# Depthwise convolutions in two tap chains over 1024 columns, issued by the free convolution buffer, with the channel norm between query units

### Which function is being tuned?

```python
h = rmsnorm(x, norm_g)
z = h @ w_in     # columns: u_a | gate_a | glu_val | glu_gate | gate_b | q | gate_c
...
# head group B: Conformer convolution module
a = glu_val * jax.nn.sigmoid(glu_gate)
ext = jnp.concatenate([state, a], axis=1)                 # 30 rows of state ahead
y = depthwise_conv(ext, w_dw) + b_dw                      # 31 taps, 1536 channels
y = layernorm(y, ln_g, ln_b)                              # over the 1536 channels
o_b = (jax.nn.silu(y) @ w_pw) * jax.nn.silu(gate_b)
...
y = x + concat(o_a, o_b, o_c) @ w_out                     # then a final RMSNorm
```

### What does the change do?

- Each tap is one operation over 1024 columns. Even taps add up in YB, odd taps in a new buffer ACC, and one addition merges them. ACC takes the place of the last of the six weight slots once the first loads are used; five stay.
- YB has nine positions. The first three outputs are stored to the output array y in device memory as soon as they are done, and are loaded back into other space after the units of group A; the norm's outputs LNX are placed anew to fit.
- The pairs gg, vv are no longer at fixed places: a pair is issued when the plan says that its EA buffer is free (the convolution two before it is done), and otherwise memory projections (two at a time, with one unit of group A), units of group A, and then query units fill in. The sixth pair waits until the memory projections are through.
- The statistics are emitted 12 us of planned time behind the last convolution, and the norm becomes background work of VectorE, the three stored outputs last; the last query unit is behind it.
- The planned fixed cost of VectorE's operations falls from 0.13 to 0.09 us.

```diff
         slots = [at("slot", o + 4096 * i, [2048], BF16) for i in range(NSLOT)]
+        ACC, ACCb = at("ACC", o + 4096 * (NSLOT - 1), [NPR], F32)
...
+        POS = [9, 10, 11, 3, 4, 5, 6, 7, 8, 0, 1, 2]
+
+        def y_tile(j, p):
+            oo = R_YB + 4352 * p
+            return (raw("YB", oo, [W], F32)[0],
+                    [S.buf("YB%d_0" % j, [(oo, oo + 2048)]), S.buf("YB%d_1" % j, [(oo + 2048, oo + 4096)]),
+                     S.buf("YB%d_2" % j, [(oo + 4096, oo + 4352)])])
+
         for j in range(12):
-            oo = R_YB + 4352 * j
-            YB.append(raw("YB", oo, [W], F32)[0])
-            YBb.append([S.buf("YB%d_0" % j, [(oo, oo + 2048)]), S.buf("YB%d_1" % j, [(oo + 2048, oo + 4096)]),
-                        S.buf("YB%d_2" % j, [(oo + 4096, oo + 4352)])])
+            t, tb = y_tile(j, j % 9)
+            YB.append(t)
+            YBb.append(tb)
+        YF3 = [y_tile(j, 9 + j) for j in range(3)]
...
-        LNX = [at("LNX", R_SS + 2176 * j, [W], BF16) for j in range(12)]
+        LNX = [at("LNX", R_SS + 2176 * POS[j], [W], BF16) for j in range(12)]
...
         def w_release(s):
             if recording:
                 return
-            free_slots.append(s)
+            if s < NSLOT - 1:
+                free_slots.append(s)
             w_fill()
 
...
         def stt(out, a, s, b, op0, op1, r, w, n, wa=()):
             S.op("dve", lambda e: e.scalar_tensor_tensor(out=out, in0=a, scalar=s, in1=b, op0=op0, op1=op1), r=r, w=w, wa=wa,
-                 t=n / 960 + 0.13)
+                 t=n / 960 + 0.09)
 
...
         def conv_gen(j):
             b = j % 2
             wc = C_WDW + j * 31
+            ya, yab = YB[j][:, 0:NPR], YBb[j][0:2]
             for k in range(31):
-                for h in range(2):
-                    o_ = YB[j][:, h * 512:(h + 1) * 512]
-                    i_ = EA[b][:, 2 + k + h * 512:2 + k + h * 512 + 512]
-                    if k == 0:
-                        ts(o_, i_, col(wc), col(C_BDW + j), ALU.mult, ALU.add, [EAb[b][0], CSb], [YBb[j][h]], 400)
-                    else:
-                        stt(o_, i_, col(wc + k), o_, ALU.mult, ALU.add, [EAb[b][0], CSb, YBb[j][h]], [YBb[j][h]], 512)
+                i_ = EA[b][:, 2 + k:2 + k + NPR]
+                o_, ob = (ya, yab) if k % 2 == 0 else (ACC[:], [ACCb])
+                if k == 0:
+                    ts(o_, i_, col(wc), col(C_BDW + j), ALU.mult, ALU.add, [EAb[b][0], CSb], ob, 800)
+                elif k == 1:
+                    ts(o_, i_, col(wc + k), None, ALU.mult, None, [EAb[b][0], CSb], ob, 800)
+                else:
+                    stt(o_, i_, col(wc + k), o_, ALU.mult, ALU.add, [EAb[b][0], CSb] + ob, ob, NPR)
                 yield
+            tt(ya, ya, ACC[:], ALU.add, yab + [ACCb], yab, NPR)
+            yield
             sq_half(j, 0)
...
             sq_half(j, 1)
             sq_add(j, 1)
+            if j < 3:
+                S.dma("sp", lambda e: e.dma_start(out=y_d[128 * j:128 * j + 128, 0:W], in_=YB[j][:]), r=YBb[j], w=[spb[j]])
             yield
+
+        spb = [S.buf("sp%d" % j) for j in range(3)]
 
...
-        na, nk = 1, 0
-        for j in range(9):
-            a_end = round(24 * (j + 1) / 9)
-            al = a_units[na:a_end]
-            na = a_end
-            kl = kv_units[round(12 * j / 5):round(12 * (j + 1) / 5)] if j < 5 else []
-            main = [] if j == 0 else [("gg", j), ("vv", j)]
-            seq = []
-            rest = al
-            for x in range(max(len(main), len(rest), len(kl))):
-                for lst in (main, rest, kl):
-                    if x < len(lst):
-                        seq.append(lst[x])
-            for kind, i in seq:
-                run_unit(kind, i)
-        flush_mix()
-        for j in (9, 10):
-            run_unit("gg", j)
-            run_unit("vv", j)
-
         def q_unit(c):
...
-        q_unit(0)
-        run_unit("gg", 11)
-        run_unit("vv", 11)
-        for c in range(1, 5):
-            q_unit(c)
-        bg_need("conv11")
-
...
-        act(RS[:], RS[:], AF.Sqrt, [RSb], [RSb], W, scale=1.0, bias=EPS)
-        S.op("dve", lambda e: e.reciprocal(out=RS[:], in_=RS[:]), r=[RSb], w=[RSb], t=1.3)
-        for j in range(12):
-            tt(YB[j][:], YB[j][:], MU[:], ALU.subtract, YBb[j] + [MUb], YBb[j], W)
-            tt(YB[j][:], YB[j][:], RS[:], ALU.mult, YBb[j] + [RSb], YBb[j], W)
-            act(LNX[j][0][:], YB[j][:], AF.Silu, YBb[j] + [CSb], [LNX[j][1]], W, scale=col(C_LNG + j), bias=col(C_LNB + j))
-        for c in range(5, 8):
-            q_unit(c)
+        def pair(j):
+            run_unit("gg", j)
+            run_unit("vv", j)
+
+        def idle(j):
+            return j < 2 or "conv%d" % (j - 2) in done
+
+        def stats():
...
+        def ln_gen(js, first):
+            if first:
+                act(RS[:], RS[:], AF.Sqrt, [RSb], [RSb], W, scale=1.0, bias=EPS)
+                S.op("dve", lambda e: e.reciprocal(out=RS[:], in_=RS[:]), r=[RSb], w=[RSb], t=7.0)
+                yield
+            for j in js:
+                y, yb = YF3[j] if j < 3 else (YB[j], YBb[j])
+                tt(y[:], y[:], MU[:], ALU.subtract, yb + [MUb], yb, W)
+                tt(y[:], y[:], RS[:], ALU.mult, yb + [RSb], yb, W)
+                act(LNX[j][0][:], y[:], AF.Silu, yb + [CSb], [LNX[j][1]], W, scale=col(C_LNG + j), bias=col(C_LNB + j))
+                yield
+
+        al = collections.deque(a_units[1:])
+        kl = collections.deque(kv_units)
+        ql = collections.deque(range(8))
+        j = 1
+        ready = None
+        back = False
+        while j < 12 or al or kl or ql:
+            if ready is None and "conv11" in done:
+                ready = S.t["dve"] + 12
+            if ready is not None and S.t["pe"] >= ready:
+                ready = 1e9
+                stats()
+                bg.append(("ln0", ln_gen((9, 10, 11, 3, 4, 5, 6, 7, 8), True)))
+            if j < 12 and idle(j) and not (j == 5 and kl):
+                pair(j)
+                j += 1
+            elif kl:
+                for _ in range(2):
+                    if kl:
+                        run_unit(*kl.popleft())
+                if al:
+                    run_unit(*al.popleft())
+            elif al:
+                run_unit(*al.popleft())
+            else:
+                if not back:
+                    back = True
+                    flush_mix()
+                    for i in range(3):
+                        S.dma("sp", lambda e, i=i: e.dma_start(out=YF3[i][0][:], in_=y_d[128 * i:128 * i + 128, 0:W]), r=[spb[i]], w=YF3[i][1])
+                    bg.append(("ln1", ln_gen((0, 1, 2), False)))
+                if j < 12:
+                    bg_need("conv%d" % (j - 2))
+                    continue
+                if ql[0] == 7:
+                    bg_need("ln1")
+                run_unit("q", ql.popleft())
+        assert ready == 1e9
+        bg_need("ln1")
```

More of the change, by code:

```diff
@@ L31 @@
 TOP = 229344
+TRACE = False
 class Buf:
@@ L366, in tt @@
         def tt(out, a, b, op, r, w, n, wa=()):
-            S.op("dve", lambda e: e.tensor_tensor(out=out, in0=a, in1=b, op=op), r=r, w=w, wa=wa, t=n / 960 + 0.13)
+            S.op("dve", lambda e: e.tensor_tensor(out=out, in0=a, in1=b, op=op), r=r, w=w, wa=wa, t=n / 960 + 0.09)
         def ts(out, a, s1, s2, op0, op1, r, w, n, wa=()):
             if s2 is None:
-                S.op("dve", lambda e: e.tensor_scalar(out=out, in0=a, scalar1=s1, scalar2=None, op0=op0), r=r, w=w, wa=wa, t=n / 960 + 0.13)
+                S.op("dve", lambda e: e.tensor_scalar(out=out, in0=a, scalar1=s1, scalar2=None, op0=op0), r=r, w=w, wa=wa, t=n / 960 + 0.09)
             else:
                 S.op("dve", lambda e: e.tensor_scalar(out=out, in0=a, scalar1=s1, scalar2=s2, op0=op0, op1=op1), r=r, w=w, wa=wa,
-                     t=n / 960 + 0.13)
+                     t=n / 960 + 0.09)
         def stt(out, a, s, b, op0, op1, r, w, n, wa=()):
             S.op("dve", lambda e: e.scalar_tensor_tensor(out=out, in0=a, scalar=s, in1=b, op0=op0, op1=op1), r=r, w=w, wa=wa,
-                 t=n / 960 + 0.13)
+                 t=n / 960 + 0.09)
         bg = collections.deque()
@@ L690, in run_unit @@
         def run_unit(kind, i):
+            if TRACE:
+                print("%8.1f dve %8.1f bg %d  %s %d" % (S.t["pe"], S.t["dve"], len(bg), kind, i))
             if kind == "u":
@@ L705, in run_unit @@
                 flush_mix()
+            elif kind == "q":
+                q_unit(i)
             elif kind == "vv":
@@ new lines, in idle @@
+        def idle(j):
+            return j < 2 or "conv%d" % (j - 2) in done
+        def stats():
+            zz = []
+            for src, sbs in ((SS, [SSb]), (QS, QSb)):
+                z, s = pz(), ps()
+                zz.append((z, s))
+                acopy(HI[:], src[:], sbs, [HIb], W)
+                tt(LO[:], src[:], HI[:], ALU.subtract, sbs + [HIb], [LOb], W)
+                for part, pb in ((HI, HIb), (LO, LOb)):
```

(9 more changed lines are left out.)

### What did one profiled run look like?

The page is one execution under the profiler, slowest core; times in us unless marked ns, Lnnn a source line. Parts: engine busy times, 40 slices in busy tenths (PEclk is TensorE's granted clock), DMA queues, the critical chain, the costliest instruction groups (busy, mean ns, idle before and its releaser), DMA issues.

```text
span 2058.6 us, 29518 instructions; the slowest of 8 cores (2049.6 to 2058.6 us)
## 1 busy us (share of the span) xinstructions
PE 1872.5 (91%) x11592; PEld 943.0 (46%) x11592; DVE 957.1 (46%) x1331; ACT 338.7 (16%) x605; POOL 142.6 (7%) x270
## 2 busy tenths in 40 slices
PE   2769999999999999999579999989989999999697
PEld 1435555565544554444235445444444444444243
DVE  4545696691996989799970111120000010101244
ACT  4531110111101100100141332331000010101010
POOL 0000010011100000000001111100010000000000
PEclk9989999999999999999789999999999999999899
DMA  8755667587754454444226888635469367755787
GB/s 237 218 133 95 107 108 126 103 138 120 124 93 74 83 93 73 74 82 78 42 41 108 140 140 138 103 70 87 83 113 212 97 153 149 154 114 132 202 288 242
DMA packets 76297, 255.84 MB, mean 124 GB/s; under 512 B 11552, under 2 KB 17824, under 8 KB 68384
## 3 DMA queue, kind: packets, MB, share of 16 engines
q0 software_dynamic: 39328, 153.76, 46.1%
q1 hardware_dynamic: 36832, 100.19, 15.6%
HBM read 368.89 MB, written 38.78 MB: 198 GB/s over the span
## 4 chain that ended last, share of the span: by engine, by line
PE 80%; DVE 7%; issue 6%; DMA 4%; ACT 3%; DVEq 0%; ACTq 0%; SPq 0%
PE pz L355 70%; PE ps L355 10%; DMA wo<-w_out 2%; DVE YB L367 1%; DMA XT<-x 1%; DVE YB L377 1%; DVE HT L435 1%; ACT pz L361 1%; ACT L361 1%; ACT XN L416 1%; DVE SQ L367 0%; DVE YB L488 0%; DVE CCB L367 0%; ACT XN L411 0%; PE ps L433 0%
## 5 line engine op out<-in xcount | busy, mean ns | idle before, releaser
L355 PE MATMUL pz<-HT,slot 128*128 128x512 bf16 x4864 | 1151.8, 382 | 6.3 <-DVE CCB L367 2.8
L355 PE MATMUL ps<-HT,slot 128*128 128x64 bf16 (+1 forms) x2432 | 469.7, 199 | 24.7 <-ACT QB L364 15.2
L377 DVE SCALAR_TENSOR_TENSOR YB<-EA,CS,YB 128x512 f32<-128x512 f32 x720 | 479.3, 747 | 0.0
L355 PEld LDWEIGHTS pz<-HT,slot 128*128 128x128 bf16 x4864 | 332.1, 98 | 308.2 <-issue 18.8
L355 PEld LDWEIGHTS ps<-HT,slot 128*128 128x128 bf16 x2432 | 233.7, 98 | 307.8 <-issue 34.5
L367 DVE TENSOR_TENSOR YT<-pz,XR 128x512 f32<-128x512 f32 (+1 forms) x54 | 37.2, 690 | 296.2 <-PE pz L355 237.8
L331 POOL DMA_DIRECT2D slot<-w_in x152 | 81.1, 535 | 1056.9 <-PE ps L355 785.7
L355 PE MATMUL pz<-wo,CCA 128*128 128x512 bf16 (+1 forms) x648 | 148.9, 379 | 0.8 <-ACT SGC L361 0.8
L355 PE MATMUL pz<-wo,CCB 128*128 128x512 bf16 (+1 forms) x648 | 148.7, 379 | 0.0
L937 ACT ACTIVATE JK<-YT 128x512 bf16<-128x512 f32 (+1 forms) x72 | 45.4, 630 | 474.2 <-DVE YT L367 474.1
L361 ACT ACT_TABLE_LOAD x42 | 53.9, 1283 | 405.7 <-PE ps L355 198.0
(11 more groups left out here) (144 smaller groups left out, 1123.4 us busy)
## 6 DMA issues: line engine op xcount, KB each, us to landing
slot<-w_in POOLq DMA_DIRECT2D x152, 512.0 KB, 6.3
wo<-w_out POOLq DMA_DIRECT2D x32, 1024.0 KB, 23.0
XT<-x SPq DMA_DIRECT2D x8, 2048.0 KB, 14.1
XR<-x SPq DMA_DIRECT2D x64, 256.0 KB, 8.7
y<-YT SPq DMA_DIRECT2D x64, 256.0 KB, 8.5
YF<-y SPq DMA_DIRECT2D x8, 1536.0 KB, 8.6
y<-YF SPq DMA_DIRECT2D x8, 1536.0 KB, 11.1
slot<-w_mem_k POOLq DMA_DIRECT2D x16, 512.0 KB, 8.8
```

The lines of the kernel that those rows point to most:

```text
L355: S.op("pe", lambda e: e.matmul(out, lhsT=lhsT, rhs=rhs, start=start, stop=stop), r=r, w=w, t=max(64, n) / 2400 + 0.0025)
L377: S.op("dve", lambda e: e.scalar_tensor_tensor(out=out, in0=a, scalar=s, in1=b, op0=op0, op1=op1), r=r, w=w, wa=wa, t=n / 960 + 0.13)
```

### How fast was the old version?

| | before |
|---|---|
| median of 3 runs | 2062.04 us (2060.23 to 2290.06) |
| profiled execution's own time | 2060.53 us |
| its span on the slowest core | 2058.6 us |
| granted TensorE clock, mean of that core | 0.972 |
| TensorE matmul busy | 1872.5 us (91%) |
| VectorE busy | 957.1 us (46%) |
| ScalarE busy | 338.7 us (16%) |
| busy tenths of TensorE in 40 slices | 2769999999999999999579999989989999999697 |
| busy tenths of VectorE in 40 slices | 4545696691996989799970111120000010101244 |

### What did the forecast say?

TensorE was taken to bound the whole kernel, VectorE the part where the change acts. Gains of 44 us less 20 of losses gave 24, rounded up a little for shorter VectorE work: 2035 us, range 2014 to 2062.

### What happened to the run time?

The kernel now needs 2.8% more time.

The changed kernel takes 2118.49 us (median of 9 runs) where the kernel before takes 2061.66: a ratio of 1.028, 95% interval 1.0267 to 1.029. It is 57 us slower, where 27 us less were forecast. In the profiled execution its slowest core shows a span of 2117.1 us, its fastest 2087.4 us; all cores of the kernel before lie within 9 us of each other there.

A forecast was written before the change was run, and what follows sets the result against it.

The forecast's parts named there:

- the sixth weight slot: Where DMA is 0.91 busy: one weight slot fewer may cost 5 us more.
- way to a slower kernel: Lag over twelve outputs (some 40 us) plus 3 us stalls in eight cache-load iterations give 2082 us; chance of slower 0.06.
- 44 us: Convolution stage: what can be won from two TensorE waits and a slow clock, 24 + 15 + 5.
- 24.1 us for the statistics over channels: After the convolutions: TensorE stands 24.1 us until the convolution sums are ready for the statistics; counted as winnable.
- 15.2 us for the norm: Last query units: TensorE stands 15.2 us until the norm of all twelve outputs releases their buffers; counted as winnable.
- 5 us for a slow clock behind them: After the two gaps: granted clock 0.76, 85 matmuls in 16.3 us where about 12 would do; put at 5 us.
- VectorE's lag: From the sixth output on: VectorE runs behind a too short plan, so TensorE should wait some 10 us behind it.
- 5 at the statistics: At the statistics: TensorE should wait 5 us because VectorE runs behind its plan.
- Its own rate: Convolution outputs: the plan allows nothing for waits, perhaps 3.5 us an output, with no reset from the sixth on.
- The cost of a convolution tap: Convolutions on VectorE: two operations, 1.33 us, become one of about 1.20; with the 1.2 us merge, some 3 us less per output.

### Why was the prediction wrong?

**The main cause is the sixth weight slot.** The change takes one of six weight buffers for its second sum. The prediction gave this 5 us; it costs 51. With this slot alone taken from the kernel before, the time went from 2061.5 to 2113.3 us; with it alone given back to the changed kernel, from 2118.5 to 2067.2. The two totals agree within 1 us: 51.7 us for the slot and 5.7 us for all else make the measured 57. That they agree so well is partly luck, as the slot's price does not fall in the same places. Taken from the kernel before, the slot costs 2.2 us in the convolution stage, 38.0 in the stage of group B's gates and 15.1 in that of group C's, and the output projection is 2.5 us shorter; taken from the changed order, it costs 12.2, 28.5 and 15.5, and the output projection is 6.2 us shorter. Why the gate stage loses 9 us more in the old order was not tried.

**Why one slot of six costs that much.** The stage of group B's gates does not take weights evenly. A gate unit takes two loads in 15 us, then the scores of four samples take four loads of cached keys within about 2.4 us of matmuls, and the pointwise product needs a fifth load at once. With six slots the pointwise weights are under way 7 us before the burst; with five their load is issued when the gate unit's last slot comes free, and TensorE stands 3.8 to 6 us in each of the first four iterations. In the next four, where the cached values are read, it stands for the units' own weights, 15.5 us in all. The traces show that the wait is at the issue and not in the transfer: GpSimd sat idle for 6.83 us and issued the load right after TensorE released the slot, and with five slots in the kernel before the pointwise loads took 6.1 us from issue to landing against 9.1. By the Trainium skill, page "DMA: Bandwidth & Descriptors", section on the anatomy of one DMA on the gpsimd path, a DMA's semaphore wait is on the issuing sequencer, before dispatch; the trace agrees, by that 6.83 us.

**The step that failed is the sizing of this term.** The prediction looked at DMA's share, 0.91 of the busiest 80 us, took the slot for a question of bandwidth, and put stalls of 3 us for each of eight iterations, 24 us, only into its way to a slower kernel. Three things were missing. First, the waits themselves are larger: 17.7 us for the pointwise weights and 15.5 for the units' own make 33 us in the changed kernel's gate stage. Second, the clock: with five slots in the kernel before, TensorE's matmuls of this stage took 278.2 us in place of 263.5, at a mean granted clock of 0.92 in place of 0.98. After one of its pauses, of 3.9 us up to 1142.96, the granted clock is 0.50 for 4 us, which is the lower of the two levels, 1.2 and 2.4 GHz, and back at 1.00 from 1149 us on (windows: length, busy us and instructions of PE, PEld, DVE, ACT, POOL, then granted clock, DMA share, GB/s):

```profile
1143.00:1147.00 4.00, 4.00 (x14) 1.53 (x15) 1.40 (x2) 1.37 (x6) 0.00 (x0) 0.50 1.05 155
1147.00:1149.00 2.00, 2.00 (x10) 0.87 (x9) 0.00 (x0) 0.00 (x0) 0.00 (x0) 0.60 0.99 197
1149.00:1153.00 4.00, 4.00 (x33) 2.15 (x32) 1.37 (x2) 0.71 (x5) 0.53 (x1) 1.00 1.05 204
```

The pointwise product's matmuls over 512 columns in the changed kernel (ns: shortest, median, longest) show both levels; in the kernel before the longest took 390:

```profile
L366 PE MATMUL pz<-LNX,slot x276: 376/380/634, 1127.7 to 1432.0; 128*128 128x512 bf16 x138
```

Third, the stage of group C's gates, where the first output weights (wo) are loaded over the memory of the slots. In the kernel before TensorE's wait for them in this stage is 4.7 us, after the change 16.9; that the slot is the reason is shown by the kernel before with five slots, where this stage grew by 15.1 us too. GpSimd's queue shows how: TensorE first uses these weights at 1515.1 us in the kernel before and at 1555.2 with five slots. Before, the second and third load were issued 32 and 17 us ahead of that; with five slots GpSimd stands 37.6 us behind the first, until TensorE releases the slots under the second, and issues the rest 1 us ahead (GpSimd, before and then with five slots, the issues behind the first):

```profile
1482.86 0.53 POOL L872 DMA_DIRECT2D wo<-w_out  x1 [14.61 <-PE pz L355]
1498.47 0.53 POOL L872 DMA_DIRECT2D wo<-w_out  x1 [15.08 <-PE pz L355]
```

```profile
1554.21 5.86 POOL L873 DMA_DIRECT2D wo<-w_out  x11 [37.60 <-PE pz L356]
```

**The waits that could be won were won, and others came in their place.** The prediction counted 44 us: two waits of TensorE, 24.1 us for the statistics over channels and 15.2 us for the norm, and 5 us for a slow clock behind them. In the changed kernel with six slots the waits for the statistics' HI, 24.4 us in all before, are down to 2.9 and the one for the norm is gone, so 36.7 us of waits were won; what the clock gave was not isolated. But all waits of TensorE in the convolution stage come to 58 us against 57, since it now waits 27.1 us for the gate buffer of group A (SGt) and 8.0 for the statistics' second part LO, both through VectorE, and 5.7 for weights of the memory projections. The stage ends 4.5 us later. The term that was too small here is VectorE's lag.

**VectorE's lag behind its plan was seen, and taken at half its size.** The order of instructions is fixed by a plan of VectorE's times, which was too short. The prediction had 10 us for TensorE's wait behind VectorE and 5 at the statistics; in the changed kernel they measured 27 and 11 (8.0 for LO, 2.9 for HI). Its own rate, 3.5 us for each of the seven outputs from the sixth on, would have made 24 of the 15. The rows of the changed kernel show the chain: taps in VectorE's queue ahead of CCA, whose end lets ScalarE read the small PSUM buffer into SGt, which lets TensorE go on (timelines of VectorE, ScalarE and TensorE; start us, length us, what, idle time before and what ended it):

```profile
847.25 1.28 DVE L388 SCALAR_TENSOR_TENSOR ACC<-EA,CS,ACC 128x1024 f32<-128x1024 f32 x1
848.45 0.28 DVE L388 SCALAR_TENSOR_TENSOR CCA<-ps,CS,SGt 128x64 bf16<-128x64 f32 x1
848.83 1.28 DVE L388 SCALAR_TENSOR_TENSOR CCA<-pz,CS,SGt 128x1024 bf16<-128x1024 f32 x1
...
850.21 0.22 ACT L372 ACTIVATE SGt<-ps 128x64 f32<-128x64 f32 x1 [15.59 <-DVE CCA L388]
...
850.58 0.21 PE L366 MATMUL ps<-HT,slot 128*128 128x64 bf16 x1 [12.54 <-ACT SGt L372]
```

That the short plan is behind the larger part of these waits is shown by the run with measured times in the plan and six slots: from 450 us on, the waits for SGt, LO and HI fell from 38.1 to 10.3 us, and the kernel took 2055.5 us, 11.7 less than without and 0.3% less than the kernel before. In the same run a new wait of 17.7 us came up ahead of 450 us, behind a ScalarE that stood in its own order of work, so that the three waits fell only to 28.0 us in all; how the time would come out without the new one was not tried.

**What was right.** The cost of a convolution tap: two operations of 0.67 us, 1.33 us together, became one of 1.20, as forecast from the slope between two widths, and VectorE's busy time fell by 41 us (957.1 to 916.1). The Trainium skill, page "VectorE: DVE Perf Modes", section on the TRN2 errata, says that each operation from SBUF pays a fixed extra time; the trace agrees in that half as many operations for the same columns take 0.13 us less for each tap. What these 41 us are worth by themselves no run shows: none has the new taps in the old order. The way to a slower kernel that the prediction named, lag and slot together, is the one that came about, but its losses of 64 us fell short as well: 57 us slower, with 36.7 us of waits won on the way, means losses of about 94, of which 51 are the slot's.

### What carries over to other kernels?

Count a ring of weight buffers by the largest burst that is taken from it, not by DMA's mean share: look in the loading queue for the issue that lies closest ahead of its use, and see what one buffer fewer moves behind it. A buffer given up for one stage is given up for every later stage that shares the ring or its memory; look there for its price, and look whether space that is written late (here two outputs of another group) can serve instead. If the order of instructions is fixed by a plan, its durations should be start-to-start times from a trace, and the plan has to hold every engine that stands in the chain, or the queue falls behind it.

### What did the runs show of the hardware?

Pauses of about 4 us cost TensorE more than themselves. With one slot fewer in the kernel before, 23 us of added idle time in the gate stage came with 15 us of slower matmuls, at a mean granted clock of 0.92 in place of 0.98. Behind one such pause, of 3.9 us, the granted clock was 0.50 for 4 us and 0.60 for the next 2.

With five slots the cores also drift apart: the fastest and the slowest core lie 25 to 31 us apart after the change and 25 to 28 in the kernel before with one slot fewer, against 7 to 16 in the kernel before and 10 to 19 in the changed order with six slots. So part of the slot's price on the slowest core is this spread: on the median core the slot costs 43 us in the kernel before and 45 in the changed order. In the kernel before with one slot fewer the slowest core stood 52 us for the weights of the units, of the pointwise product and of the first output columns, the fastest 37; on the slowest a unit's load took 7.7 us from issue to landing in the gate stage, on the fastest 6.2. Why the same loads land later on some cores was not tried.
